# Moving the last eight value rows of a tile into the next round of a one-core encoder layer

## The chip, the cores and the metric

The kernel runs on one core of a Trainium2 chip. The metric is the time of one execution in microseconds (us), as the device measures it. Before the change the median of three runs is 3923.41 us (3916.94 to 3925.06).

## The reference, cut to what matters

One step of a one-layer streaming encoder on 1024 prompt tokens and 64 sample tokens, D = 1024: an input norm, a mixer (an RWKV-7 group and a differential attention group side by side, then `w_out`), a norm, a PEER layer, a last norm. The change touches the PEER layer and the last norm. For each token, product keys choose 8 x 16 = 128 experts:

```python
idx = jnp.take_along_axis(cidx, sel, axis=-1)          # 128 experts per token
gate = jax.nn.softmax(top, axis=-1)
u = jnp.take(u_tab, idx, axis=0)                       # first table, 16384 x 1024
act = gelu(einsum('thed,td->the', u, xb))
vv = jnp.take(v_tab, idx, axis=0)                      # second table, 16384 x 1024
f = einsum('the,thed->td', gate * act, vv)
h = LayerNorm_2(alpha * h + f)
```

## The kernel before

**Segments, tiles, rounds.** The prompt is cut into four segments of 256 tokens with two tiles of 128 each (tiles 0 to 7); the sample is segment 4 with tile 8 of 64. The mixer works by segments, PEER by tiles. Each tile needs 128 gathers of the first table (one for each expert slot: 128 tokens' rows, 512 KB) and 128 of the second (one for each token: its 128 experts' rows, 512 KB; 64 for tile 8). `plan` (271) writes one order for all engines. Round g holds the first-table work of tile g, the second-table work of tile g-1, and a share of the mixer steps of the next segment. Rounds 0 to 7 come from `spread` (224), rounds 8 and 9, with no mixer left, from `alternate` (248). An even round from 2 on begins a segment: its first mixer steps are one input norm for each tile ("tile"), then "lora", "end", "raw". An odd round begins in the middle of a segment: "p1", then "out" of the attention. Each mixer step has a weight for u steps and one for v steps (`cuts`, 199, and `BUDGET`, 196), and `spread` deals the round's 64 u and 64 v steps out by these weights.

**Gathers.** A piece is four gathers. POOL issues all of them in the order of the plan (`u_piece` 760, `v_piece` 769, both through `gather`, 757), a piece at the first of its two steps. There are two rings, each of two pieces: `ring_u` and `ring_v`. Before it writes a place of a ring again, POOL waits until the row there was used: `u_used`, which DVE raises, or `v_summed`, which PE raises. POOL works strictly in order, so a wait for one ring also holds back the other's gathers.

**First table.** DVE multiplies each landed row by the token's state and sums it into `dots` (1461), two rows a step. After the last one ACT applies Gelu (848) and DVE multiplies by the gates into `wgt` (1484).

**Second table.** PE turns the weights (1126), ACT copies them (842) and lays them out in blocks of eight tokens (`spread_block`, 816), and PE multiplies each landed row by its block and adds it in PSUM in `pacc` (1114), a half (512 columns) a step. When all are in, DVE adds `pacc` to the tile's state (1477), which sets `f_read`, and norms it (`layer_norm`, 1422). PE's turn for the next tile writes into `pacc` too and waits for `f_read` (1123).

**Round boundary.** `spread` puts "open" first and "close" last. At "close" g ACT takes Gelu of tile g and the root for the norm of tile g-1; DVE waits for all rows of tile g-1, sums, waits for Gelu, makes the weights, norms tile g-1:

```python
elif kind == "close":
    if g > 0:
        v.wait_ge(S["v_summed"], pieces_before(g) * PIECE)      # 1476
        tl.told(v.scalar_tensor_tensor(x, x, ALPHA, pacc...), S["f_read"])
    if g < len(TILES):
        tl.next(S["gelu_done"])
        v.tensor_tensor(wgt..., dots..., gates...)              # 1484
    if g > 0:
        layer_norm(x, st2, mv2, sd2, ...)                       # 1487
```

At "open" g PE turns the weights of tile g-1 and ACT spreads its first two blocks; POOL waits there for the indices of tile g. The finished tile is stored by POOL behind the fifth second-table piece of the next one (801).

Of the kernel before, what the change touches and what calls it, by code (L numbers as in the profile page):

```python
# [28 lines left out]
ALU = mybir.AluOpType  # L29
# [25 lines left out]
PIECE = 4  # L55
# [168 lines left out]
def spread(g, mixes):  # L224

    left_u = [(q, part) for q in range(u_pieces(g)) for part in range(2)] if g < len(TILES) else []
    left_v = [(q, c) for q in range(v_pieces(g - 1)) for c in range(2)] if g > 0 else []
    n_u, n_v = len(left_u), len(left_v)
    order = [("open", g, None)]
    all_u, all_v = sum(x[1] for x in mixes), sum(x[2] for x in mixes)  # L230
    sum_u = sum_v = 0.0
    for name, free_u, free_v in mixes:
        order.append(("mix", None, name))
        sum_u, sum_v = sum_u + free_u / all_u, sum_v + free_v / all_v
        while True:
            due_u = bool(left_u) and n_u - len(left_u) < round(sum_u * n_u)
            due_v = bool(left_v) and n_v - len(left_v) < round(sum_v * n_v)
            if due_u:
                order.append(("u", g, left_u.pop(0)))
            if due_v:  # L240
                order.append(("v", g - 1, left_v.pop(0)))
            if not due_u and not due_v:
                break
    assert not left_u and not left_v
    return order + [("close", g, None)]


def alternate(g):

    us = [("u", g, (q, part)) for q in range(u_pieces(g)) for part in range(2)] if g < len(TILES) else []  # L250
    vs = [("v", g - 1, (q, c)) for q in range(v_pieces(g - 1)) for c in range(2)]
    out, n = [], BESIDE if us else 0
    for i in range(n):
        out += us[i * len(us) // n:(i + 1) * len(us) // n] + vs[2 * i:2 * i + 2]
    return [("open", g, None)] + out + vs[2 * n:] + [("close", g, None)]
# [15 lines left out]
def plan():  # L271
# [4 lines left out]
    for s in SEGMENTS[:-1]:  # L276
# [3 lines left out]
        for g in rounds:  # L280
# [4 lines left out]
            order += spread(g, mixes[at:end])  # L285
# [35 lines left out]
def build(nc, ins, outs):  # L321
# [3 lines left out]
    with ctx:  # L325
# [420 lines left out]
        def _(pool):  # L746
# [44 lines left out]
            for kind, g, arg in order:  # L791
                if kind == "open" and g < len(TILES):
# [15 lines left out]
        def _(act):  # L808
# [29 lines left out]
            def extra(kind, g):  # L838
# [6 lines left out]
                elif kind == "close":  # L845
                    if g < len(TILES):
                        act.wait_ge(S["u_used"], u_before(g + 1) * PIECE)
                        act.activation(dots[:, 0:u_slots(g)], dots[:, 0:u_slots(g)], ACT.Gelu).then_inc(S["gelu_done"], 1)
                    if g > 0:
                        rows = TILES[g - 1][0].rows  # L850
                        tl.next(S["mv2s"])
                        act.activation(sd2[0:rows, :], mv2[0:rows, 1:2], ACT.Sqrt, bias=eps_ln[0:rows, :]).then_inc(S["sd2s"], 1)
# [547 lines left out]
        def _(v):  # L1400
# [66 lines left out]
            def extra(kind, g):  # L1467
                if kind == "open" and g < len(TILES):
# [3 lines left out]
                elif kind == "close":  # L1472
                    if g > 0:
                        r = slice(0, TILES[g - 1][0].rows)
                        x = h1[r, (g - 1) % 4, :]
                        v.wait_ge(S["v_summed"], pieces_before(g) * PIECE)
                        tl.told(v.scalar_tensor_tensor(x, x, ALPHA, pacc[r, :, :].rearrange("p a n -> p (a n)"), ALU.mult, ALU.add), S["f_read"])  # L1477
                    if g < len(TILES):
                        seg, t = TILES[g]
                        n = u_slots(g)  # L1480
                        tl.next(S["gelu_done"])
                        if g > 0:
                            v.wait_ge(S["weight_turned"], g)
# [317 lines left out]
```

## Time and profile before

| | us |
|---|---|
| median of 3 runs (lowest, highest) | 3923.41 (3916.94, 3925.06) |
| profiled execution, its own time | 3912.64 |
| its span in the trace | 3910.5 |
| busy: PE 2815.8, DVE 2502.7, POOL 2360.7, ACT 659.2 | 72%, 64%, 60%, 17% |
| first-table gathers on POOL, 1088, mean 1.110 | 1208.0 |
| second-table gathers on POOL, 1032, mean 1.058 | 1092.3 |
| bytes moved: 1330.61 MB, of them 1145.45 MB by the gathers' queue | mean 340 GB/s |

The profiled execution is 10.8 us below the median and its span 2.1 us below its own time. A busy share is an average over stages with different limits, so the stretches in the section of rows say more than this table. The DMA share is the mean busy share of the core's 16 DMA engines; where they are never without work the column shows 1.02 or 1.03.

### The profile page before, as it was taken

The numbers are of one execution on the slowest core, as the hardware profiler recorded it, in microseconds if no ns is written. First come the engines' busy times: TensorE is split into PE (matmuls) and PEld (weight loads), VectorE is DVE, ScalarE is ACT, GpSimd is POOL, SyncE is SP. The second block draws the span as 40 slices with busy tenths as digits, with TensorE's granted clock in tenths as the row PEclk, the third lists the DMA queues.
The fourth block names the chain that finished last, engine by engine and source line by source line (L and its number), as shares of the span: only waits on it lengthen the run. The fifth ranks groups of instructions, "written<-read, shape, count | busy, mean of one in ns | idle before, by whom it ended". The sixth has DMA issues, their size and how long they took to land.

```text
span 3910.5 us, 49152 instructions
## 1 busy us (share of the span) xinstructions
PE 2815.8 (72%) x18591; PEld 1495.7 (38%) x18591; DVE 2502.7 (64%) x5849; ACT 659.2 (17%) x1879; POOL 2360.7 (60%) x2194
## 2 busy tenths in 40 slices
PE   6887357887857887768568787876566667586577
PEld 5667335554613444446125444543122222231111
DVE  3436989777795676768856667769655565673411
ACT  3331112331101222201012222100011111000000
POOL 0000356776457777775567767755667777667775
PEclk9998677898978899889789998988778777788799
DMA  3215678999789999998899999998999999999998
GB/s 129 74 38 192 251 263 307 366 397 395 296 311 406 377 399 378 388 408 327 325 366 393 384 382 364 396 381 297 338 402 401 406 383 395 398 378 381 409 397 333
DMA packets 372965, 1330.61 MB, mean 340 GB/s; under 512 B 40348, under 2 KB 75576, under 8 KB 361592
## 3 DMA queue, kind: packets, MB, share of 16 engines
q0 software_dynamic: 314576, 1145.45, 76.0%
q1 hardware_dynamic: 58152, 182.02, 12.4%
q8 instruction: 147, 2.41, 0.2%
q14 instruction: 90, 0.74, 0.0%
HBM read 1315.76 MB, written 11.29 MB: 339 GB/s over the span
## 4 chain that ended last, share of the span: by engine, by line
POOL 26%; DMA 15%; PE 11%; DVE 9%; issue 9%; ACT 1%; DVEq 0%; ACTq 0%
POOL ring_u L757 13%; POOL ring_v L757 13%; DMA ring_v<-in_peer_v,idx_t 8%; PE pacc L1114 6%; DMA ring_u<-in_peer_u,idx 6%; DVE ring_u L1461 2%; PE pm L1075 2%; DMA ring_u<-in_peer_v,idx_t 1%; PE pm L1089 1%; DVE arena L1717 1%; DVE arena L1718 1%; DVE arena L1720 1%; PE pm L1306 1%; DVE arena L1719 1%; PE pm L1320 1%
## 5 line engine op out<-in xcount | busy, mean ns | idle before, releaser
L757 POOL DMA_INDIRECT ring_u<-in_peer_u,idx x1088 | 1208.0, 1110 | 966.2 <-DVE gates L1706 396.1
L1461 DVE CUSTOM_DVE_ANT_0 ring_u<-ring_u,h 128x1024 f32<-128x1024 f32 x1088 | 1300.9, 1225 | 616.1 <-DMA ring_u<-in_peer_u,idx 587.9
L1114 PE MATMUL pacc<-ring_v,spread_w 128*32 128x512 f32 x4128 | 1123.2, 703 | 524.5 <-DMA ring_v<-in_peer_v,idx_t 517.7
L757 POOL DMA_INDIRECT ring_v<-in_peer_v,idx_t x1032 | 1092.3, 1058 | 538.8 <-issue 285.0
L1114 PEld LDWEIGHTS pacc<-ring_v,spread_w 128*32 128x32 f32 x4128 | 181.6, 118 | 1227.2 <-DMA ring_v<-in_peer_v,idx_t 1016.4
L1075 PE MATMUL pm<-hT,wts 128*128 128x256 f32 (+2 forms) x2656 | 520.8, 354 | 10.5 <-DMA wts<-in_sets 6.0
L1075 PEld LDWEIGHTS pm<-hT,wts 128*128 128x128 f32 x2656 | 445.3, 200 | 121.8 <-issue 63.2
L1089 PE MATMUL pm<-arena 64*64 64x64 f32 (+1 forms) x6256 | 324.6, 239 | 94.6 <-DVE arena L1544 36.9
L1089 PEld LDWEIGHTS pm<-arena 64*64 64x64 f32 x6256 | 259.1, 142 | 225.4 <-issue 80.4
L1075 PE MATMUL pm<-wts,hT 128*128 128x384 f32 (+1 forms) x576 | 198.7, 499 | 7.0 <-DMA wts<-in_sets 7.0
L1075 PE MATMUL pm<-wts,mixT 128*128 128x128 f32 (+1 forms) x1152 | 146.8, 282 | 9.9 <-DVEq L543 4.6
L1075 PEld LDWEIGHTS pm<-wts,mixT 128*128 128x128 f32 (+1 forms) x1152 | 138.3, 191 | 27.7 <-issue 24.0
L1075 PEld LDWEIGHTS pm<-wts,hT 128*128 128x128 f32 (+1 forms) x576 | 107.6, 189 | 93.1 <-issue 34.6
L1477 DVE SCALAR_TENSOR_TENSOR h<-h,pacc 128x1024 f32<-128x1024 f32 (+1 forms) x9 | 11.0, 1219 | 206.5 <-PE pacc L1114 206.4
L1716 DVE MAX8 arena<-arena 128x8 f32<-128x128 f32 (+3 forms) x216 | 62.0, 287 | 73.2 <-ACT arena L1039 67.4
L1083 PE MATMUL pm<-block_in,arena 128*128 128x128 f32 (+1 forms) x72 | 15.0, 380 | 119.0 <-DVE arena L1434 119.0
L1094 PE MATMUL pm<-arena,block_in 128*128 128x256 f32 (+1 forms) x360 | 100.3, 398 | 0.0
L1461 DVE DVE_READ_ACCUMULATOR2_ANT dots<- 128x1 f32 x1088 | 88.4, 81 | 0.0
L1615 DVE MEMSET pm<- 64x64 f32 (+1 forms) x48 | 6.2, 130 | 119.4 <-PE pm L1306 119.2
L1083 PE MATMUL pm<-block_in,h 128*128 128x128 f32 (+1 forms) x72 | 16.9, 415 | 90.5 <-DVE h L1434 90.5
L1306 PE MATMUL pm<-arena 64*128 64x512 f32 (+4 forms) x224 | 76.0, 505 | 0.2 <-ACT arena L985 0.2
L1320 PE MATMUL pm<-arena 128*128 128x128 f32 (+2 forms) x328 | 59.7, 340 | 22.2 <-ACT arena L996 20.1
(233 smaller groups left out, 2732.1 us busy)
## 6 DMA issues: line engine op xcount, KB each, us to landing
wts<-in_sets SPq DMA_DIRECT2D x82, 1536.0 KB, 9.3
ring_u<-in_peer_u,idx POOLq DMA_INDIRECT x1088, 7.8
ring_v<-in_peer_v,idx_t POOLq DMA_INDIRECT x1032, 7.9
wts<-in_sets SPq DMA_DIRECT2D x11, 1024.0 KB, 16.9
arena<-in_subkeys SPq DMA_DIRECT2D x5, 1024.0 KB, 12.7
arena<-in_x_prompt SPq DMA_DIRECT2D x8, 512.0 KB, 10.8
out<-arena SPq DMA_DIRECT2D x64, 64.0 KB
out<-h POOLq DMA_DIRECT2D x8, 512.0 KB, 8.0
```

The costliest lines, as they stand in the source:

```text
L757: pool.indirect_dma_start(out=out, out_offset=None, in_=table, in_offset=bass.IndirectOffsetOnAxis(ap=index.bitcast(U32), axis=0)).then_in ...
L1075: x = pe.matmul(out, lhs(k), rhs(k), start=(k == 0), stop=(k == KT - 1 and not more))
L1089: x = pe.matmul(pm[h, bank, col:col + width], lhs[h], rhs[h], start=start, stop=stop, skip_group_check=True)
L1094: pe.matmul(pm[:, bank, 0:w], ident[:, :], old.rearrange("p c n -> p (c n)")[:, 0:w], start=True, stop=False, skip_group_check=True)
L1114: x = pe.matmul(pacc[out, c, :], spread_w[:, blocks % 2, quad, place % EIGHTH, :], row[:, c * 512:(c + 1) * 512], start=(place == 0), stop ...
L1306: x = pe.matmul(pm[0:r, bank, 0:m], qT[hc, sl(s, t)], keysT[hc, n:n + m], start=True, stop=True)
L1320: x = pe.matmul(pm[0:r, 4, 0:P], attT[0:m, b, 0:r], vals[0:m, b, :], start=(b == 0), stop=(b == nb - 1))
L1461: v.tensor_tensor_reduce(ring_u[:, row, :], ring_u[:, row, :], h1[:, g % 4, :], 1.0, 0.0, ALU.mult, ALU.add, dots[:, slot:slot + 1]).then_ ...
L1716: tl.link(v.max(values[:, 0:8], x))
L1717: tl.link(v.max_index(places[:, 0:8], values[:, 0:8], x))
L1718: tl.link(v.match_replace(work, values[:, 0:8], x, LOW))
L1719: tl.link(v.max(values[:, 8:16], work))
```

## The change

"open" is split into "list" (POOL's and DVE's wait for the indices) and "open" (the turn of the weights), "close" into "weigh" (Gelu and the product with the gates) and "sum" (the sum, the root and the norm of a tile). In rounds 1 to 6 the last four v steps of tile g-1 (`BEHIND`: two pieces, eight tokens' rows) are not in the round. They stand in round g+1, dealt over its first two mixer steps (`HEAD`), and behind these steps come "sum" of that tile and "open" for the next. So this holds for tiles 0 to 5 and in rounds 2 to 7; tiles 6, 7 and 8 are summed at the end of rounds 7, 8 and 9 as before, with "weigh" now ahead of "sum". The 60 v steps left are dealt over the mixer steps from the third on. POOL's store, the rings and all counts of instructions stay. Of the diff the removed bodies of `spread` and of two lines of `alternate` are left out:

```diff
--- before.py
+++ after.py
@@ -221,38 +221,57 @@
     return [("ranks", 1, 1), ("first", 1, 2), ("second", 1, 2)]
 
 
-def spread(g, mixes):
...
+def u_steps(g):
+    return [(q, part) for q in range(u_pieces(g)) for part in range(2)]
+
+
+def v_steps(g):
+    return [(q, c) for q in range(v_pieces(g)) for c in range(2)] if g >= 0 else []
+
+
+HEAD = 2
+BEHIND = 2 * HALVES
+
+
+def spread(g, mixes, over):
+
+
+    rows_v = v_steps(g - 1)
+    before, now = (v_steps(g - 2)[-BEHIND:], rows_v[:len(rows_v) - BEHIND]) if over else (v_steps(g - 2)[-BEHIND:], rows_v)
+    order = [("list", g, None)] + ([] if before else [("open", g, None)])
+    parts = [(mixes[:HEAD], g - 2, before), (mixes[HEAD:], g - 1, now)] if before else [(mixes, g - 1, now)]
+    left_u, all_u, sum_u = u_steps(g), sum(x[1] for x in mixes), 0.0
+    n_u = len(left_u)
+    for some, tile, left_v in parts:
+        n_v, all_v, sum_v = len(left_v), sum(x[2] for x in some), 0.0
+        for name, free_u, free_v in some:
+            order.append(("mix", None, name))
+            sum_u, sum_v = sum_u + free_u / all_u, sum_v + free_v / all_v
+            while True:
+                due_u = bool(left_u) and n_u - len(left_u) < round(sum_u * n_u)
+                due_v = bool(left_v) and n_v - len(left_v) < round(sum_v * n_v)
+                if due_u:
+                    order.append(("u", g, left_u.pop(0)))
+                if due_v:
+                    order.append(("v", tile, left_v.pop(0)))
+                if not due_u and not due_v:
+                    break
+        assert not left_v
+        if tile == g - 2:
+            order += [("sum", tile, None), ("open", g, None)]
+    assert not left_u
+    return order + [("weigh", g, None)] + ([] if over or g == 0 else [("sum", g - 1, None)])
 
 
 def alternate(g):
 
...
+    us = [("u", g, x) for x in u_steps(g)] if g < len(TILES) else []
+    vs = [("v", g - 1, x) for x in v_steps(g - 1)]
     out, n = [], BESIDE if us else 0
     for i in range(n):
         out += us[i * len(us) // n:(i + 1) * len(us) // n] + vs[2 * i:2 * i + 2]
-    return [("open", g, None)] + out + vs[2 * n:] + [("close", g, None)]
+    out = [("open", g, None)] + ([("list", g, None)] if us else []) + out + vs[2 * n:]
+    return out + ([("weigh", g, None)] if us else []) + [("sum", g - 1, None)]
 
 
 def ring_homes():
@@ -282,7 +301,7 @@
             while end < len(mixes) and (g == rounds[-1] or half < 2.0 * (FIRST_ROUND if g == 0 else (g - rounds[0] + 1) / s.tiles)):
                 half += share[end]
                 end += 1
-            order += spread(g, mixes[at:end])
+            order += spread(g, mixes[at:end], 0 < g < SEGMENTS[-1].first_tile - 1)
             at = end
     for g in range(SEGMENTS[-1].first_tile, len(TILES) + 1):
         order += alternate(g)
@@ -789,7 +808,7 @@
                 pool.dma_start((y_s if seg.sample else y_p)[0, r, :], h1[0:seg.rows, g % 4, :]).then_inc(S["y_stored"], 16)
 
             for kind, g, arg in order:
-                if kind == "open" and g < len(TILES):
+                if kind == "list":
                     seg, t = TILES[g]
                     pool.wait_ge(S["idx_ready"], g + 1)
                     if folds(g) > 1:
@@ -842,14 +861,13 @@
                     tl.link(act.activation(wgt_t[:, 0:rows], pacc[:, 0, 0:rows], ACT.Copy))
                     spread_block(g - 1, 0)
                     spread_block(g - 1, 1)
-                elif kind == "close":
-                    if g < len(TILES):
-                        act.wait_ge(S["u_used"], u_before(g + 1) * PIECE)
-                        act.activation(dots[:, 0:u_slots(g)], dots[:, 0:u_slots(g)], ACT.Gelu).then_inc(S["gelu_done"], 1)
-                    if g > 0:
-                        rows = TILES[g - 1][0].rows
-                        tl.next(S["mv2s"])
-                        act.activation(sd2[0:rows, :], mv2[0:rows, 1:2], ACT.Sqrt, bias=eps_ln[0:rows, :]).then_inc(S["sd2s"], 1)
+                elif kind == "weigh":
+                    act.wait_ge(S["u_used"], u_before(g + 1) * PIECE)
+                    act.activation(dots[:, 0:u_slots(g)], dots[:, 0:u_slots(g)], ACT.Gelu).then_inc(S["gelu_done"], 1)
+                elif kind == "sum":
+                    rows = TILES[g][0].rows
+                    tl.next(S["mv2s"])
+                    act.activation(sd2[0:rows, :], mv2[0:rows, 1:2], ACT.Sqrt, bias=eps_ln[0:rows, :]).then_inc(S["sd2s"], 1)
 
             def turned(s, t):
 
@@ -1465,26 +1483,24 @@
                 pass
 
             def extra(kind, g):
-                if kind == "open" and g < len(TILES):
+                if kind == "list":
                     if folds(g) > 1:
                         v.wait_ge(S["h1_twin"], 16)
                         v.wait_ge(S["folded"], 1)
-                elif kind == "close":
+                elif kind == "weigh":
+                    seg, t = TILES[g]
+                    n = u_slots(g)
+                    tl.next(S["gelu_done"])
                     if g > 0:
-                        r = slice(0, TILES[g - 1][0].rows)
-                        x = h1[r, (g - 1) % 4, :]
-                        v.wait_ge(S["v_summed"], pieces_before(g) * PIECE)
-                        tl.told(v.scalar_tensor_tensor(x, x, ALPHA, pacc[r, :, :].rearrange("p a n -> p (a n)"), ALU.mult, ALU.add), S["f_read"])
-                    if g < len(TILES):
-                        seg, t = TILES[g]
-                        n = u_slots(g)
-                        tl.next(S["gelu_done"])
-                        if g > 0:
-                            v.wait_ge(S["weight_turned"], g)
-                        v.tensor_tensor(wgt[:, 0:n], dots[:, 0:n], gates[:, seg.n % 2, t, 0:n], ALU.mult).then_inc(S["weight_ready"], 1)
-                        v.wait_ge(S["weight_ready"], g + 1)
-                    if g > 0:
-                        layer_norm(x, st2, mv2, sd2, TILES[g - 1][0].rows, ln2, S["mv2s"], S["sd2s"], S["y_ready"])
+                        v.wait_ge(S["weight_turned"], g)
+                    v.tensor_tensor(wgt[:, 0:n], dots[:, 0:n], gates[:, seg.n % 2, t, 0:n], ALU.mult).then_inc(S["weight_ready"], 1)
+                    v.wait_ge(S["weight_ready"], g + 1)
+                elif kind == "sum":
+                    r = slice(0, TILES[g][0].rows)
+                    x = h1[r, g % 4, :]
+                    v.wait_ge(S["v_summed"], pieces_before(g + 1) * PIECE)
+                    tl.told(v.scalar_tensor_tensor(x, x, ALPHA, pacc[r, :, :].rearrange("p a n -> p (a n)"), ALU.mult, ALU.add), S["f_read"])
+                    layer_norm(x, st2, mv2, sd2, TILES[g][0].rows, ln2, S["mv2s"], S["sd2s"], S["y_ready"])
 
             def mixing(steps):
                 for kind, s, j in steps:
```

## Rows read from the trace of the kernel before

**Rows 1.** The page's 40 slices of 98 us: DMA share in tenths, GB/s moved

```profile
DMA  3215678999789999998899999998999999999998
GB/s 129 74 38 192 251 263 307 366 397 395 296 311 406 377 399 378 388 408 327 325 366 393 384 382 364 396 381 297 338 402 401 406 383 395 398 378 381 409 397 333
```

**Rows 2.** Table by stretches of 25 us; last columns granted clock, DMA share, GB/s

```profile
1475.00:1500.00 25.00, 19.65 (x227) 10.84 (x227) 16.95 (x39) 3.75 (x12) 17.20 (x16) 1.00 1.03 412
...
1550.00:1575.00 25.00, 24.32 (x119) 16.17 (x119) 18.47 (x33) 5.18 (x16) 17.21 (x14) 0.89 0.85 316
...
1850.00:1875.00 25.00, 6.41 (x16) 1.14 (x16) 23.00 (x98) 0.00 (x0) 10.94 (x11) 0.64 0.55 183
...
1975.00:2000.00 25.00, 16.91 (x79) 5.41 (x80) 12.93 (x18) 2.58 (x5) 12.57 (x14) 0.79 0.69 250
...
2800.00:2825.00 25.00, 16.72 (x96) 6.93 (x96) 8.45 (x14) 2.60 (x12) 12.17 (x13) 0.77 0.70 263
```

**Rows 3.** The same table over the three stops of the transfers at segment starts

```profile
1153.00:1172.00 19.00, 8.76 (x49) 3.79 (x50) 16.50 (x24) 2.87 (x6) 4.44 (x4) 0.64 0.34 118
1973.00:1988.00 15.00, 7.56 (x48) 3.51 (x48) 13.64 (x21) 2.78 (x6) 3.99 (x5) 0.69 0.49 179
2799.00:2814.00 15.00, 6.42 (x41) 2.21 (x42) 9.41 (x15) 1.06 (x3) 4.30 (x5) 0.69 0.53 201
```

**Rows 4.** Timeline of POOL: start, us, instruction, idle before and its releaser

```profile
1145.41 1.94 POOL L757 DMA_INDIRECT ring_v<-in_peer_v,idx_t  x1 [0.31 <-issue]
...
1166.47 1.60 POOL L757 DMA_INDIRECT ring_v<-in_peer_v,idx_t  x1 [19.12 <-PE pacc L1114]
...
1170.89 0.93 POOL L757 DMA_INDIRECT ring_v<-in_peer_v,idx_t  x1 [0.30 <-issue]
...
1983.47 1.09 POOL L757 DMA_INDIRECT ring_v<-in_peer_v,idx_t  x1 [10.10 <-PE pacc L1114]
...
2809.11 0.94 POOL L757 DMA_INDIRECT ring_v<-in_peer_v,idx_t  x1 [9.56 <-PE pacc L1114]
```

**Rows 5.** Timeline of DVE at the end of round 1 and the start of round 2

```profile
1147.61 1.22 DVE L1477 SCALAR_TENSOR_TENSOR h<-h,pacc 128x1024 f32<-128x1024 f32 x1
...
1148.86 0.29 DVE L1484 TENSOR_TENSOR wgt<-dots,gates 128x128 f32<-128x128 f32 x1
...
1153.59 1.22 DVE L1434 TENSOR_TENSOR h<-h,ln 128x1024 f32<-128x1024 f32 x1
...
1154.85 1.42 DVE L1426 BATCH_NORM_STATS2 arena<-arena 128x6 f32<-128x512 f32 x2
...
1159.34 1.23 DVE L1434 TENSOR_TENSOR arena<-arena 128x1024 f32<-128x1024 f32 x1
...
1160.59 1.23 DVE L1461 CUSTOM_DVE_ANT_0 ring_u<-ring_u,h 128x1024 f32<-128x1024 f32 x1
```

**Rows 6.** Timeline of PE at the start of round 2

```profile
1160.71 1.94 PE L1083 MATMUL pm<-block_in,arena 128*128 128x128 f32 x8 [10.96 <-DVE arena L1434]
...
1162.58 5.58 PE L1114 MATMUL pacc<-ring_v,spread_w 128*32 128x512 f32 x32
```

**Rows 7.** The sum of a tile: the page's group of line 1477, and one instance

```profile
L1477 DVE SCALAR_TENSOR_TENSOR h<-h,pacc 128x1024 f32<-128x1024 f32 (+1 forms) x9 | 11.0, 1219 | 206.5 <-PE pacc L1114 206.4
...
1965.35 1.22 DVE L1477 SCALAR_TENSOR_TENSOR h<-h,pacc 128x1024 f32<-128x1024 f32 x1 [17.07 <-PE pacc L1114]
```

**Rows 8.** Timeline at the middle of a segment: PE at 1546, POOL at 1565

```profile
1546.74 0.69 PE L1327 MATMUL pm<-block_in,arena 128*128 128x128 f32 x2 [5.75 <-DVE arena L1630]
...
1565.44 1.68 POOL L757 DMA_INDIRECT ring_u<-in_peer_u,idx  x1 [4.13 <-DVE dots L1461]
```

**Rows 9.** Timeline of DVE and POOL at 1969 us, beside a norm

```profile
1969.23 0.81 DVE L1430 TENSOR_SCALAR h<-h,mv,sd 128x1024 f32<-128x1024 f32 x1
...
1969.26 0.93 POOL L757 DMA_INDIRECT ring_v<-in_peer_v,idx_t  x1 [0.30 <-issue]
...
1970.50 1.61 POOL L757 DMA_INDIRECT ring_v<-in_peer_v,idx_t  x1 [0.30 <-issue]
```

More of the change, by code:

```diff
@@ L221, in cuts @@
     return [("ranks", 1, 1), ("first", 1, 2), ("second", 1, 2)]
-def spread(g, mixes):
[L226 to L245, printed above, removed]
+def u_steps(g):
+    return [(q, part) for q in range(u_pieces(g)) for part in range(2)]
@@ L248, in alternate @@
 def alternate(g):
-    us = [("u", g, (q, part)) for q in range(u_pieces(g)) for part in range(2)] if g < len(TILES) else []
-    vs = [("v", g - 1, (q, c)) for q in range(v_pieces(g - 1)) for c in range(2)]
+    us = [("u", g, x) for x in u_steps(g)] if g < len(TILES) else []
+    vs = [("v", g - 1, x) for x in v_steps(g - 1)]
     out, n = [], BESIDE if us else 0
```

## The prediction

> **What bounds the kernel now.** I read the 40 slices first. From the seventh slice to the last but one the DMA engines stand at 7 to 9 tenths, mostly 9, and GB/s near 400; the slices around 1.1, 1.9 and 2.7 ms fall to 296 to 338 [rows 1]. So the kernel is bound by its transfers, with holes. The table of short stretches says how deep: in an ordinary stretch the share is 1.03 at 412 GB/s [rows 2], which is the ceiling here, so one gather of 512 KB costs 0.524 MB / 412 GB/s = 1.27 us there. POOL issues one in 0.93 + 0.30 = 1.24 us [rows 4], hardly faster. The bytes don't change. A gain can only come from holes that close, a loss from holes that open. That is how I add up.
>
> Two kinds of holes show. One lies in the query stage of each segment, bound by DVE: 23.0 us busy of 25, share 0.55 [rows 2]; three of these. The other lies at the start of rounds 2, 4 and 6. Against 1.03 the stretches lack (1.03 - 0.34) / 1.03 x 19 = 12.7, 7.9 and 7.3 us, 27.9 us together [rows 3]. The timeline of POOL says why: it stands 19.12, 10.10 and 9.56 us for a row that PE must free [rows 4]. `ring_v` is full of the next tile's first eight rows. PE can't take them before the sum, the turned weights and the first input norm. DVE does these one after another: sum 1147.61, weights 1148.86, norm of the old tile up to 1154.8, input norm 1154.85 to 1160.57 [rows 5]; then PE transposes, and starts on the rows at 1162.58 [rows 6]. At 1965.35 (and alike at 2791.5) DVE has stood 17.07 us for the last rows before it can begin at all [rows 7]; with the long wait at the end, which the change doesn't touch, that is most of the 206.4 us in the group.
>
> **The change, part by part.** In rounds 2, 4 and 6 the ring holds, at the same moment, the old tile's last eight rows, whose weights are long spread. What frees them is only the input norm.
>
> *Round 2.* DVE ends the u rows at 1147.6 and the weights at 1148.4, input norm (5.7 us [rows 5]) at 1154.1, PE's transposes (1.94) at 1156.1, and 3.9 us after the start of its burst (1162.58 to 1166.47) [rows 4, 6] the first place is free: 1160.0. Before it was 1166.5. In POOL's queue the next piece is now a u piece, not a third v piece; its places are free at 1147.6, so it issues four rows to 1152.6. Four v rows follow to 1165.0, four u rows to 1169.9. The next u piece needs rows that DVE uses behind the sum and the old tile's norm. Last rows summed about 1168 (second input norm to 1162.2, transposes, half the 5.58 us burst), sum 1.22, norm 5.6 (1149.2 to 1154.8), first use 1.2: 1176.0. So POOL stops again for 6.1 us. Closed: 12.7 - 6.1 = 6.6 us.
>
> *Round 4.* Here rows are late, not DVE. DVE doesn't stand at the sum; its first input norm runs in the 17.07 us. POOL's stop of 10.10 us began at 1973.4; now it has three u pieces and a v piece in turn. The last rows are summed about 1980, sum and norm end at 1987, the next u row is used at 1988.3; from 1973.4 POOL has 12 rows x 1.24 = 14.9 us to issue, to 1988.3. No stop: 7.9 us closed.
>
> *Round 6.* One input norm, and the two mixer steps of the head are "tile" and "lora", so seven u steps stand ahead of the sum; nothing holds the u ring: 7.3 us closed. Together 6.6 + 7.9 + 7.3 = **21.8 us gained.**
>
> *What pays for it.* By the plan's arithmetic the v steps run two to four steps behind at the start of a query stage and one more at its end; round 1's topk loses another. So four times one step of two rows, eight rows, leave stretches where DVE sets the pace and the engines idle (0.55), and go to stretches at 1.03. Each costs 1.27 us: **10.2 us lost**. Bounds: nothing, if the query stages shorten with PE's load, to all 24 rows that each pair of rounds shifts out of query, topk and head, 30 us. I take eight because topk in rounds 3 and 5 ends on late rows [rows 7], so there a row less is time saved.
>
> *Odd rounds (3, 5, 7).* Eight rows must now be in and summed within "p1" and "out", where one v step stood. DVE's wait at the sum has the next u row and the RWKV mean queued behind it, PE's wait at "open" the chunk steps; ACT waits for the mean and variance as before. By "state" the count of v steps is equal again. Before, PE stood 5.75 us there for the attention output, which DVE did behind the old tile's norm, and POOL then 4.13 us for a u place [rows 8]. The norm now stands behind "out", over chunk steps that need nothing of DVE. Against it eight rows of 1.24 = 9.9 us to wait for, while POOL has eight rows queued behind them. Bounds a boundary: -5.75 and +9.9 us. I take zero, as both rings are full and the engines have 10 us of work in that wait.
>
> *The rest.* "weigh" ahead of "sum" takes 0.29 us from between the last row and the turned weights [rows 5]; ACT still does the root first, which comes later: nothing. Gelu's and the root's instructions are the same in number. SP's queue isn't passed. POOL's store stays behind the fifth v piece, 12 gathers later: nothing. Rounds 8 and 9 keep their order of gathers: nothing.
>
> Sum: -21.8 + 10.2 = **-11.6 us**. The profiled execution would go from 3912.6 to 3901.0; it lies 10.8 us under the median of the runs, and I forecast the median: 3923.4 - 11.6 = **3911.8 us**, 0.30% faster. About 0.2%, 7.8 us, is what a measurement can tell from no change.
>
> **The rivals.**
> - *The hole only moves (no change).* The old tile's norm stands ahead of the five u steps of "lora" in rounds 2 and 4. For: my own 6.1 us, with round 4 closed to the microsecond. If each even boundary keeps a stop of 6.1 us and round 6 one as well, 27.9 - 18.3 = 9.6 us are gained, 10.2 paid: 3924. Against: in round 6 no norm stands there. Chance 0.23.
> - *Odd boundaries open (slower).* One mechanism: DVE stands at the sum for rows issued late, the u ring isn't emptied, POOL stops behind its next u piece. It decides once the wait outlasts the eight rows queued, 9.9 us. Price: a stop as at an even boundary now, 7.3 us, three times, 21.9: 3911.8 + 21.9 = 3933.7. For: POOL already stops for a u place there [rows 8], and 0.85 over 1550 to 1575 [rows 2]. Against: the count is level by "state". Chance 0.16.
> - *More than I count.* The query stages lose nothing and the 5.75 us of PE [rows 8] halve at three boundaries: 3923.4 - 21.8 - 8.6 = 3893. Chance 0.13.
> - *The norm blocks the gathers.* A moved norm now always runs beside a running stream. If its 0.81 us scaling and its two passes of 1.22 held POOL, six norms would cost 6 x 3.3 = 19.6 us: 3931. Against: beside the scaling a gather took 0.93 as usual, the next 1.61 [rows 9]. Chance 0.04. The Trainium skill, SBUF — State Buffer, "SBUF: two separate sides", has VectorE and GpSimd share a pair of ports by an exclusive lock, in which "the other fully blocks"; beside the scaling the trace shows no such block [rows 9].
> - That the change doesn't do what it says is excluded for tiles 0 to 5 by the plan; tiles 6 and 7 are left as they were, and I count nothing for them.
>
> **How the numbers follow.** Forecast 0.44, within about 6 us either way (3905 to 3918: each stop is known to some 2 us, and the paid rows between 4 and 12). So a sixth of it, 0.08, falls inside 0.2%. Faster: 0.36 + 0.13 = 0.49, and 0.03 from the first rival's lower edge: 0.52. Same: 0.08 + 0.19 = 0.27. Slower: 0.16 + 0.04 + 0.01 = 0.21. The range reaches from the third rival with little beyond, 3889, to the second, 3934.
>
> **What would show it.** Right: POOL's stops at the starts of rounds 4 and 6 fall from 10.10 and 9.56 us to under 3, in round 2 from 19.12 us to two of about 7 and 6; the DMA share over those stretches is over 0.8; DVE's waits of 17 us at the sum become under 8. The query stretches near 0.55 get a little emptier. At odd boundaries a wait of up to 10 us at line 1477's sum with the share still near 1.0. Wrong: stops of 6 us or more in rounds 4 and 6, each costing its length; or shares under 0.8 within 40 us of the start of rounds 3, 5 and 7, which is the slower case.

## The result, and the profile after

Over 20 runs each the kernel before takes 3925.01 us in the median and the changed one **3944.28 us**: ratio 1.0049 (1.0036 to 1.0063). It is 19 us slower, where 11.6 us faster was forecast. The profiled execution after took 3937.26 us, span 3935.5.

The page's slices, as in [rows 1]:

```profile
DMA  3215678999889999998999999998999999999998
GB/s 128 72 39 186 251 265 301 360 386 395 303 323 372 376 376 405 387 400 312 345 355 368 382 384 354 390 378 306 369 389 394 393 396 376 407 378 385 409 397 333
```

Slices 12, 20 and 29, behind the segments' starts, are fuller: 323, 345 and 369 for 311, 325 and 338 GB/s. Slices 9, 13, 15, 19, 21, 22, 25, 30 to 32 and 34 are thinner by 7 to 34 GB/s, and 16, 33 and 35 fuller. So the transfers stand less at the starts and more behind them. The table of stretches, answering [rows 2, 3] (last columns granted clock, DMA share, GB/s):

```profile
1153.00:1172.00 19.00, 10.44 (x59) 5.24 (x60) 15.94 (x23) 3.88 (x9) 6.12 (x7) 0.71 0.69 249
...
1550.00:1575.00 25.00, 19.11 (x95) 9.90 (x95) 15.40 (x24) 3.86 (x18) 18.92 (x19) 0.86 1.02 404
1982.00:1997.00 15.00, 11.44 (x53) 7.42 (x54) 10.93 (x15) 3.48 (x14) 7.94 (x9) 0.77 0.97 386
1995.00:2010.00 15.00, 5.48 (x33) 3.29 (x31) 14.83 (x26) 2.27 (x6) 9.93 (x7) 0.79 0.59 185
...
2791.00:2806.00 15.00, 10.98 (x43) 1.96 (x42) 5.80 (x14) 0.31 (x1) 10.87 (x12) 1.00 1.01 385
```

In rounds 2 and 6 the 0.34 and 0.53 have become 0.69 and 1.01. In round 4 the hole has moved and not closed: 0.97 over 1982 to 1997, but behind it 0.59 and 185 GB/s over 15 us, where before the change it was 0.49 and 179 [rows 3]. Next POOL, against [rows 4]: the stops that are left, and two new ones.

```profile
1164.05 1.09 POOL L776 DMA_INDIRECT ring_v<-in_peer_v,idx_t  x1 [12.10 <-PE pacc L1132]
...
1224.92 0.94 POOL L776 DMA_INDIRECT ring_v<-in_peer_v,idx_t  x1 [12.14 <-PE pacc L1132]
...
1998.24 1.68 POOL L776 DMA_INDIRECT ring_u<-in_peer_u,idx  x1 [5.86 <-DVE dots L1479]
2045.94 0.93 POOL L776 DMA_INDIRECT ring_v<-in_peer_v,idx_t  x1 [13.41 <-PE pacc L1132]
```

The stop of 5.86 us in round 4 has its cause on DVE, where the norm of the old tile stands ahead of the u rows:

```profile
1995.48 1.22 DVE L1452 TENSOR_TENSOR h<-h,ln 128x1024 f32<-128x1024 f32 x1
1996.74 1.23 DVE L1479 CUSTOM_DVE_ANT_0 ring_u<-ring_u,h 128x1024 f32<-128x1024 f32 x1
```

The stops of 12.14 and 13.41 us stand ahead of the fifth piece of the new tile (V.4). Before the change POOL passed that point of the rounds without a stop; its stops of 6.43 and 6.99 us stood four pieces further on (V.8). PE shows what POOL waited for, some 45 us behind the place shown in [rows 6]:

```profile
1200.49 6.16 PE L1132 MATMUL pacc<-ring_v,spread_w 128*32 128x512 f32 x18 [1.40 <-DMA ring_v<-in_peer_v,idx_t]
1206.58 10.63 PE L1093 MATMUL pm<-hT,wts 128*128 128x256 f32 x48
...
1218.34 5.32 PE L1093 MATMUL pm<-wts,hT 128*128 128x384 f32 x16
1223.60 1.07 PE L1132 MATMUL pacc<-ring_v,spread_w 128*32 128x512 f32 x8
```

At 1206.6 PE leaves the rows for "raw" and comes back at 1223.60 for one step. It had done only the first half (columns 0 to 511) of the piece V.2, the third of tile 1. A piece's four rows are given back in its second step, so for 17 us four of the ring's eight places held rows that were half used. The table over the two stretches, the stop and what follows:

```profile
1212.00:1224.00 12.00, 12.00 (x51) 8.04 (x53) 10.54 (x21) 2.31 (x9) 0.78 (x1) 1.00 1.02 413
1224.00:1236.00 12.00, 6.78 (x36) 1.28 (x32) 0.00 (x0) 4.32 (x8) 8.65 (x10) 0.98 0.78 261
```

During POOL's stop the engines still work off what is queued (1.02); the hole comes 12 us later and is only (1.02 - 0.78) / 1.02 x 12 = 2.8 us deep. A stop of POOL is not a hole of its length. By bytes it is deeper, (412 - 261) / 412 x 12 = 4.4 us: in such a stretch the engines count as busy and move less.

DVE, against [rows 5, 7]: the weights, the input norm's wait for ACT and its end, the sums of rounds 2, 3 and 4, and then the page's group of the sum.

```profile
1150.28 0.29 DVE L1496 TENSOR_TENSOR wgt<-dots,gates 128x128 f32<-128x128 f32 x1 [0.38 <-ACT dots L866]
...
1154.11 0.16 DVE L1447 RECIPROCAL arena<-arena 128x1 f32<-128x1 f32 x1 [1.79 <-ACT arena L893]
...
1156.42 1.22 DVE L1452 TENSOR_TENSOR arena<-arena 128x1024 f32<-128x1024 f32 x1
...
1168.74 1.22 DVE L1502 SCALAR_TENSOR_TENSOR h<-h,pacc 128x1024 f32<-128x1024 f32 x1 [0.74 <-PE pacc L1132]
...
1558.30 1.22 DVE L1502 SCALAR_TENSOR_TENSOR h<-h,pacc 128x1024 f32<-128x1024 f32 x1 [8.49 <-PE pacc L1132]
...
1989.82 1.22 DVE L1502 SCALAR_TENSOR_TENSOR h<-h,pacc 128x1024 f32<-128x1024 f32 x1 [3.33 <-PE pacc L1132]
```

```profile
L1502 DVE SCALAR_TENSOR_TENSOR h<-h,pacc 128x1024 f32<-128x1024 f32 (+1 forms) x9 | 11.0, 1220 | 197.6 <-PE pacc L1132 197.6
```

The wait of 17.07 us is down to 3.33, and round 6, where it was 17.14, has none; in round 3 one of 8.49 stands at the sum, while the transfers run at 1.02 beside it.

To compare whole kernels I use one measure, worked out from each trace: of a stretch between two fixed instructions, its length less its bytes at 412 GB/s; call it **lack**. The fixed points are DVE's: the end of topk (the gates), the first operation of "lora", and the group norm that ends the chunk steps of a pair of heads ("first" and "second" below). Sums over segments 2 to 4, us:

| stretch | before | after | even heads | odd heads |
|---|---|---|---|---|
| topk's end to "lora" (the hole) | 41.5 | 27.5 | 28.1 | 40.3 |
| "lora" to the end of the first chunk steps | 13.5 | **34.1** | 16.5 | 5.1 |
| to the end of the second chunk steps | 15.0 | **26.1** | 12.9 | 13.4 |
| from segment 1's "lora" to the last tile's sum | 315 | 335 | 300 | 293 |

The head closed 14 us, and the two stretches behind it opened 31.7. By rounds the first row goes from 14.8, 13.3 and 13.4 us to 12.8, 10.9 and 3.8, so of the 14 us round 2 closed 2.0, round 4 2.4 and round 6 9.6. The last row is not a finding of its own: every kernel moves 1255 MB there, so it is the length of that part less a constant. "Heads" are the moved eight rows; the two last kernels come next. Single profiles scatter: at segment 1's "lora", ahead of which no kernel's order differs, they already lie up to 17 us apart. So verdicts are taken from the ratios, and the lack only tells where.

### The profile page after: what moved, and what is told of

Same layout as the page of the kernel before. It is cut to its first block, busy times and chain, and to the rows that moved or that the text cites. A ratio compares the mean times of both kernels' runs of the same rounds, so it can differ in the third digit from the quotient of the medians.

```text
span 3935.5 us, 49161 instructions
## 1 busy us (share of the span) xinstructions
PE 2827.8 (72%) x18591; PEld 1508.5 (38%) x18591; DVE 2498.1 (63%) x5849; ACT 659.6 (17%) x1879; POOL 2391.3 (61%) x2194
## 4 chain that ended last, share of the span: by engine, by line
POOL 27%; DVE 22%; DMA 21%; PE 19%; issue 9%; ACT 2%; ACTq 0%; PEldq 0%; DVEq 0%; SPq 0%; PEld 0%
POOL ring_u L776 14%; POOL ring_v L776 12%; DMA ring_v<-in_peer_v,idx_t 12%; DMA ring_u<-in_peer_u,idx 8%; PE pacc L1132 6%; DVE ring_u L1479 5%; PE pm L1093 5%; PE pm L1107 3%; DVE arena L1733 2%; DVE arena L1734 2%; DVE arena L1736 2%; PE pm L1112 1%; DVE arena L1735 1%; DVE arena L1732 1%; PE pm L1324 1%
## 5 line engine op out<-in xcount | busy, mean ns | idle before, releaser
L776 POOL DMA_INDIRECT ring_u<-in_peer_u,idx x1088 | 1233.3, 1134 | 971.1 <-DVE gates L1722 400.2
L1479 DVE CUSTOM_DVE_ANT_0 ring_u<-ring_u,h 128x1024 f32<-128x1024 f32 x1088 | 1296.6, 1224 | 589.6 <-DMA ring_u<-in_peer_u,idx 560.6
L1338 PE MATMUL pm<-arena 128*128 128x128 f32 (+2 forms) x328 | 69.1, 380 | 21.5 <-ACT arena L1014 19.6
```

The costliest lines, as they stand in the source:

```text
L776: pool.indirect_dma_start(out=out, out_offset=None, in_=table, in_offset=bass.IndirectOffsetOnAxis(ap=index.bitcast(U32), axis=0)).then_in ...
L1338: x = pe.matmul(pm[0:r, 4, 0:P], attT[0:m, b, 0:r], vals[0:m, b, :], start=(b == 0), stop=(b == nb - 1))
L1479: v.tensor_tensor_reduce(ring_u[:, row, :], ring_u[:, row, :], h1[:, g % 4, :], 1.0, 0.0, ALU.mult, ALU.add, dots[:, slot:slot + 1]).then_ ...
```

## The experiments

The theory after the result: **which half steps the plan puts together** decides, because half-used pieces hold the ring. Rivals were the odd boundaries, the order of weigh and sum, a thinner stream behind the heads, and gathers issued more slowly beside DVE's dots. Every ratio is to the kernel before, measured beside it.

**First, the change taken apart.** In each, `OVER` names the rounds that leave their last eight rows to the next one:

```diff
-    before, now = (v_steps(g - 2)[-BEHIND:], rows_v[:len(rows_v) - BEHIND]) if over else (v_steps(g - 2)[-BEHIND:], rows_v)
+    before = v_steps(g - 2)[-BEHIND:] if g - 1 in OVER else []
+    now = rows_v[:len(rows_v) - BEHIND] if over else rows_v
...
-            order += spread(g, mixes[at:end], 0 < g < SEGMENTS[-1].first_tile - 1)
+            order += spread(g, mixes[at:end], g in OVER)
```

`OVER = ()`, so only the split of "close" into "weigh" and "sum" is left: 

> Only the split of the boundary: weigh ahead of sum and list apart from open, but no row is kept back in any round (the set of rounds that defer is empty). Theory A (the loss comes from the rows that are moved): same as before, ratio 0.999 to 1.001. Rival C (the new order weigh before sum costs by itself): 1.002 or more, that is 8 us or more.

Measured: 0.9990 (0.9976 to 1.0004), nothing.

`OVER = (1, 3, 5)`, heads in rounds 2, 4 and 6: 

> Rows are kept back in rounds 1, 3 and 5 only, so they stand at the heads of rounds 2, 4 and 6 (segment starts). Theory A (the stop at the head is only moved behind it, to the steps end, raw and qkv, where PE is in dense products with the value ring full): ratio 1.000 to 1.003 (0 to +12 us). Rival B (the odd boundaries are what costs, and the even ones gain as forecast): 0.994 to 0.998 (-8 to -22 us).

Measured: 0.9993 (0.9977 to 1.0009), between the two ranges. The holes closed as in the change (lack 28.1) and nothing was won.

`OVER = (2, 4, 6)`, heads in rounds 3, 5 and 7: 

> Rows are kept back in rounds 2, 4 and 6 only, so they stand at the heads of rounds 3, 5 and 7 (middle of a segment). Theory A: the even rounds' own density in the attention part is denser too, so this costs little: 1.000 to 1.003. Rival B: all of the loss and the lost gain sits here, 1.006 or more (+24 us or more).

Measured: **0.9955** (0.9938 to 0.9971), 3901.58 us, faster than both kernels and outside both ranges. The odd boundaries are not what costs.

The even heads, with the next tile's first four v steps put right behind "open": 

> As the kernel with even heads only, and the next tile's first four value steps (8 rows) stand right behind open, ahead of lora, so the rows behind the head are 60 steps and not 64. Theory A (rows that left the head have to be taken while PE is in dense steps): better than the kernel with even heads alone by 4 to 12 us, ratio 0.996 to 1.001. Rival (the head itself is too long for the mixer): no better than it, or worse.

Measured: 0.9997 (0.9985 to 1.0010), no better than the even heads alone, as the rival had it. So 0 for the even heads, -18 us for the odd ones, +19 for both: neither part costs, their combination does, 37 us. Each of these plans also cuts the pieces at other places, and these runs don't separate that from the heads.

**Second, the halves of the pieces.** One half step earlier behind each head:

```diff
-                due_v = bool(left_v) and n_v - len(left_v) < round(sum_v * n_v)
+                due_v = bool(left_v) and n_v - len(left_v) < round(sum_v * n_v) + (AHEAD if tile == g - 1 else 0)
```

> The change, with the steps of the second table behind each head dealt one half step earlier, so that the piece whose first half stood alone ahead of the 'raw' products (V.2) is finished ahead of them. Phase theory: GpSimd's stop ahead of V1.4 in round 2 (12.1 us in the change's profile) and ahead of V3.4 in round 4 (13.4) shrinks below 9 us as it is with even heads alone (8.3, 8.2), and the time falls by at least 8 us from the change: ratio to before at most 1.003. Density theory (60 steps dealt over the same mixes are just thinner than the ring wants, wherever a piece's halves fall): one half step is 1/60 of the stream, the time moves by under 4 us: ratio 1.004 to 1.006. Port theory (rows are issued more slowly beside VectorE's dots): no change either, 1.004 to 1.006, and the mean gather stays at 1134 ns.

Measured: 1.0018 (0.9995 to 1.0040), 12 us better, though the two intervals just overlap. No stop is left ahead of V.4; the next ones, ahead of V.5, are 8.54 us in round 2 and 9.75 in round 4. The gathers' mean went to 1113 ns.

**Row-wise steps**: a step takes two rows over all 1024 columns, instead of four rows over one half, so each row comes free in its own step. The products are the same in number and size.

```diff
-                for k in range(PIECE):
+                for k in range(c * PIECE // 2, (c + 1) * PIECE // 2):
...
-                    x = pe.matmul(pacc[out, c, :], spread_w[:, blocks % 2, quad, place % EIGHTH, :], row[:, c * 512:(c + 1) * 512],
-                                  start=(place == 0), stop=(place == QUAD - 1), skip_group_check=True)
-                    if c == 1:
-                        x.then_inc(S["v_summed"], 1)
+                    for h in range(2):
+                        x = pe.matmul(pacc[out, h, :], spread_w[:, blocks % 2, quad, place % EIGHTH, :], row[:, h * 512:(h + 1) * 512],
+                                      start=(place == 0), stop=(place == QUAD - 1), skip_group_check=True)
+                    x.then_inc(S["v_summed"], 1)
```

In the change: 

> The change, with each step of the second table taking two rows over both halves of the columns instead of four rows over one half, so that rows come free step by step and no half-used piece sits in the ring. TensorE does the same products in number and size. Phase theory: the loss of the change (19 us over before) is for the larger part rows held half used, so the time falls by 10 us or more: ratio to before at most 1.002. Density theory: rows come free on average two rows (about 5 us) sooner, but the count of steps per stage is the same; it gains 0 to 8 us: 1.003 to 1.005. Port theory: no change, 1.005.

Measured: **0.9966** (0.9946 to 0.9986), 32 us better than the change.

In the kernel before: 

> The kernel before, with the same row-wise steps and nothing else. It tells what row-wise freeing is worth without the change: phase theory says before has few such holds in its stream, so little is won: ratio 0.997 to 1.000. If it gains as much as the change does from the same edit (10 us or more, 0.997 or less), the half-used piece is a cost of both kernels and doesn't explain the difference between them.

Measured: 1.0000 (0.9979 to 1.0020).

With odd heads: 

> Heads in rounds 3, 5 and 7 only (3901.6 us, ratio 0.9955 before) with the row-wise steps. If both gains add, the ratio is 0.991 to 0.994; if row-wise freeing only repairs what heads in every round had spoilt, it stays at 0.995 to 0.996.

Measured: 0.9946 (0.9928 to 0.9964); little more than with odd heads alone, so the two gains don't add.

With even heads: 

> Heads in rounds 2, 4 and 6 only (0.9993 before) with the row-wise steps. Phase theory: this kernel holds V1.2 and V3.2 half used for 12 us as well, so it gains like the change did: 0.994 to 0.998. If half-used pieces cost only where heads stand in every round, it stays at 0.998 to 1.000, as the kernel before did (1.000).

Measured: **0.9943** (0.9925 to 0.9961), 20 us better than without the row-wise steps. That it is the giving back here too was not tried.

**Third, was it the freeing or the shorter wait for landings?** The same row-wise products and waits, but all four rows given back in the second step:

```diff
-                    x.then_inc(S["v_summed"], 1)
+                        if c == 1:
+                            x.then_inc(S["v_summed"], 1)
```

In the change: 

> The change with the row-wise products of the run that gave 0.9966, but all four rows of a piece are given back to GpSimd in its second step, as in the change. TensorE does the same products in the same order as there and waits for the same landings. Phase theory (the loss is places held by half-used pieces): the gain of about 32 us is gone for the most part, ratio to before 1.002 to 1.006. Rival (the gain came from TensorE waiting for two rows instead of four before a step): it stays, 0.995 to 0.999.

Measured: **1.0036** (1.0021 to 1.0051). In the kernel before: 

> The kernel before with the row-wise products, the four rows of a piece given back in its second step. If row-wise products and two-row waits cost or bring nothing by themselves, and before's own cuts cost nothing, this is 0.999 to 1.002, as before and as its row-wise form (1.000). If holding costs in every plan, it is 1.003 or more.

Measured: 1.0017 (0.9999 to 1.0034). The order of the products and the landings waited for are the same in both members of each pair; only the giving back differs. It costs (1.0036 - 0.9966) x 3923 = 27 us in the change and 7 us in the kernel before, where the interval reaches nothing. The difference, 20 us, is about the loss of the change. The profiles show it at the piece V.4 in round 2: row-wise POOL stands ahead of its third row, held ahead of its first. The change with row-wise steps, POOL and then the table of stretches:

```profile
1243.70 0.93 POOL L776 DMA_INDIRECT ring_v<-in_peer_v,idx_t  x1 [8.41 <-PE pacc L1132]
```

```profile
1242.00:1254.00 12.00, 11.45 (x44) 3.24 (x41) 0.71 (x2) 4.25 (x8) 8.10 (x9) 1.00 1.03 391
```

The same with the rows held:

```profile
1246.89 0.94 POOL L776 DMA_INDIRECT ring_v<-in_peer_v,idx_t  x1 [13.46 <-PE pacc L1132]
```

```profile
1246.00:1258.00 12.00, 10.09 (x40) 2.27 (x37) 0.23 (x1) 4.29 (x8) 8.67 (x10) 1.00 0.74 249
```

There 5 us more of stop go with a stretch at 0.74 where it was full (1.03). POOL's waits for rows that PE must use add up to 214.9 us row-wise and 259.5 held in the change, 231.8 and 269.2 in the kernel before: 45 and 37 us more of waiting for 27 and 7 us more of time, so their sum doesn't tell the price.

**Fourth, is it that one hold?** In rounds 2 and 4 one half step goes from "qkv" to "end", ahead of "raw":

```diff
+            early = 1 if g in (2, 4) and tile == g - 1 and at == 1 else 0
...
-                due_v = bool(left_v) and n_v - len(left_v) < round(sum_v * n_v)
+                due_v = bool(left_v) and n_v - len(left_v) < round(sum_v * n_v) + early
```

> The change with one half step moved in each of rounds 2 and 4: the second half of piece V.2 of tiles 1 and 3 is dealt to 'end', ahead of the 'raw' products, instead of to 'qkv' behind them; nothing else moves. If those two holds (17 us each by the products' starts, with GpSimd's stops of 12.1 and 13.4 us ahead of V1.4 and V3.4) carry the loss, the two stops shrink by 5 us or more each and the ratio falls to 1.000 to 1.002. If the loss is spread over the many holds of the rounds, the stops in question shrink, others grow, and the ratio stays at 1.003 to 1.006.

Measured: 1.0053 (1.0034 to 1.0072), no better. POOL in that kernel:

```profile
1234.91 0.94 POOL L777 DMA_INDIRECT ring_v<-in_peer_v,idx_t  x1 [3.64 <-PE pacc L1133]
1274.28 0.93 POOL L777 DMA_INDIRECT ring_v<-in_peer_v,idx_t  x1 [5.89 <-PE pacc L1133]
```

The 12.14 us became 3.64 (ahead of V.5) and, 40 us on, 5.89 (V.8); in round 4 the 13.41 became 3.64 and 6.56. The hold that is easiest to see in the profile isn't the cause. That the loss is made up of many smaller ones along the rounds is what is left, and was not shown by itself.

**Fifth, the plan's phase without the change.** The kernel before with every v step dealt one half step earlier (`round(sum_v * n_v) + 1`): 

> The kernel before with its steps of the second table dealt one half step earlier, as the change had it behind its heads (1.0018 from 1.0049). If one half step earlier is worth 12 us by itself (rows come free sooner anywhere), this gives 0.996 to 0.998. If it was worth that only by where the change's pieces had been cut, this is 0.999 to 1.002.

Measured: **1.0061** (1.0038 to 1.0084): 24 us lost with no row moved to another round, and neither of the two ranges held. With row-wise steps as well: 

> The kernel before dealt one half step earlier (1.0061), now with the row-wise steps. Phase theory: the 24 us lost by half a step are places held by pieces cut at another point, and row-wise steps leave no piece half used, so the loss goes: ratio to before 0.997 to 1.001. Density theory (a step earlier makes TensorE take rows that haven't landed, or collides with other work): cutting points don't matter and it stays at 1.004 to 1.007.

Measured: **0.9949** (0.9929 to 0.9968). The same plan is the slowest of all while pieces are held, and 20 us faster than before once rows come free one by one, which is more than the theory had expected.

Does earliness go on paying? The change, row-wise, two half steps earlier behind the heads: 

> The change with row-wise steps (0.9966) and the steps behind each head dealt two half steps earlier. What is left of the interaction, heads in every round 0.9966 against 0.9943 and 0.9946 with heads in every other one: if it is that only 60 steps are dealt behind a head instead of 64, so that too few places come free there (density theory), this brings it to 0.993 to 0.995. If density there isn't it, it stays at 0.996 to 0.998.

Measured: 0.9941 (0.9922 to 0.9959). Four half steps: 

> The change with row-wise steps dealt four half steps earlier behind each head (two gave 0.9941). Earliness theory: more of the same, with less left to fill, 0.991 to 0.995. If TensorE now comes to rows that haven't landed and holds the other engines up, 0.996 or more.

Measured: 1.0012 (0.9996 to 1.0028). The kernel before, row-wise, two half steps earlier: 

> The kernel before, no step of a tile moved behind the next tile's begin, row-wise steps dealt two half steps earlier. Earliness theory (all that is left of the gain is that places come free sooner, wherever it is done): 0.992 to 0.995, as low as the change with the same two edits (0.9941). If the steps beside the next tile's first ones bring something of their own, it is 0.996 to 0.999 (the tile's rows run out two steps sooner, and the stop ahead of the next tile's first rows grows).

Measured: 1.0007 (0.9992 to 1.0022). The last two say that earliness doesn't pay as such. And one half step later (`round(sum_v * n_v) - (1 if sum_v < 0.99 else 0)`): 

> The kernel before, row-wise steps, dealt one half step later instead of earlier (0 gave 1.000, one earlier 0.9949, two earlier 1.0007). Half-step theory: what counts in the row-wise form is whether the plan is shifted by an odd number of half steps, that is how pieces of the two tables alternate in GpSimd's queue (the runs of one kind alone are 101 at an even shift, 84 at an odd one): 0.993 to 0.997. Earliness theory, with its best at one step earlier: later is worse than 0, 1.000 to 1.004.

Measured: **0.9938** (0.9916 to 0.9961), 3895.74 us, the lowest of all, as the sentence on odd shifts had it. In the kernel before, row-wise, the shifts -1, 0, +1 and +2 give 0.9938, 1.0000, 0.9949 and 1.0007: the odd ones are fast, the even ones are not, whether earlier or later. What the parity sets is which pieces of the two tables stand next to each other in POOL's queue. Counted in the plans of the six rounds, 113 pieces of the second table stand alone between two of the first at an even shift, 97 at an odd one. That this alternation is the link was not tried, and the change speaks against so simple a rule: row-wise it has 92 such pieces both unshifted (0.9966) and shifted by two (0.9941), and 89 shifted by four (1.0012).

## Why the prediction was wrong

- **What bounds the kernel: not contradicted.** Stretches at 1.02 and 1.03 are the rule in both kernels. The lack from segment 1's "lora" on (281 at 0.9938, 292 and 294 at 0.9943 and 0.9941, 315 before, 335 in the change, 340 at 1.0061) is no evidence for it, being a length less a constant. Over that part the change takes 19.4 us longer than before. By the share only 2.4 us of it is idle time (against 1.03); for the other 17 the engines count as busy, for the same bytes. So what opened is mostly thin stretches, like 1224 to 1236 with 0.78 at 261 GB/s.
- **Round 2: the hole over 19 us right in size, but it was not the whole hole.** 6.6 us were to close. The stretch of 19 us lacks (1.03 - 0.69) / 1.03 x 19 = 6.3 for 12.7. Up to "lora" only 2.0 us closed, as 1172 to 1192 ran at 0.82. The stops came as 12.10 and 3.25 us, not 7 and 6: the first place came free at 1164.0, not 1160.0. The weights stood at 1150.3, 1.9 us later than counted (the round's topk ended 2.2 us later in this profile), and the input norm then waited 1.79 us for ACT, which I had not; it ended at 1157.6 for 1154.1.
- **Round 4, "No stop: 7.9 us closed": this step failed.** POOL stood 5.86 us on the u ring, and the lack up to "lora" fell by 2.4 us. The twelve rows took 15.1 us (forecast 14.9), and the next u row came free 43.9 us behind topk's end (forecast 42.6). But POOL began with the twelve 23.0 us behind topk's end, for 27.7 in the forecast: I let it start them where its stop had begun before the change.
- **Round 6: right.** 1.01 over the stretch, no stop, and 9.6 us closed up to "lora" for 7.3.
- **The gain of 21.8 us: over-sized.** Up to "lora" 14.0 us were closed, 2.0, 2.4 and 9.6 for 6.6, 7.9 and 7.3.
- **"They go to stretches at 1.03. Each costs 1.27 us: 10.2 us lost": this step failed.** It took the stretches that receive the steps as full, and as staying full. The query and topk stages lost nearly nothing (lack from DVE's first search for the best 16 to topk's end 97.8 before, 99.0 after), while the stretches behind the heads lost 20.6 and 11.1 us: 31.7 for the 10.2 of the sum. I counted steps by stage, and never asked which halves of which pieces fell ahead of PE's long products. The re-dealing of 60 instead of 64 steps had no term in the sum at all. With the rows given back one by one the change is worth 1.0000 - 0.9966 = 0.34% (13 us) against the same edit in the kernel before; forecast were 11.6. The agreement may be chance, as an odd shift of the plan alone brings as much.
- **Odd rounds, "I take zero": the cost doesn't show.** With odd heads alone the kernel gains 18 us; in the change the wait of 8.49 us at the sum of round 3 (6.79 and 9.03 in rounds 5 and 7) lies inside the 9.9 I allowed and was covered (1.02). That the gain is due to those boundaries is not shown: a shift of the plan alone gives as much.
- **"weigh" ahead of "sum", nothing: right** (0.9990). The store and the last rounds: nothing shows against it.
- **The rivals.** "Odd boundaries open" gave 3933.7, the right side and nearly the size, by a mechanism that isn't there: a right number for a wrong reason. "The hole only moves" is nearest to what happened, and in round 4 it happened as written there: the old tile's norm stands ahead of the u steps, and POOL stops for 5.86 us, for 6.1. But that rival priced the kernel at 3924, with the 10.2 us as the only cost. The even heads alone close it to 28.1 us and gain nothing; row-wise, heads in every round lack 21.5 us at the hole and 20.9 behind "lora", an odd shift without heads 38.1 and 3.9. The larger part of the loss stands further on than that rival reached, and not by the norm. "The norm blocks the gathers" is not seen; the dots do something like it (below).
- **The range** (3889 to 3934) had no room for 3944, since no case in it combined a gain that doesn't come with a new loss.

**What stays open.** Which cuts of the rounds make up the 27 us, and why half a step moves the time by 20 to 24 us in either direction while the kernel with heads in every round goes 0.9966, 0.9941, 1.0012. In the row-wise form, kernels with heads (best 0.9941) and without (best 0.9938) end alike, so no value of the heads themselves could be shown.

## What to carry to other kernels

Where two streams are dealt out by rounding, a change that re-deals them must be charged for where the cuts fall: shift the old plan by half a unit first, and the scatter (here +24 us for the one shift in the old form, and -24, -20 and +3 in the row-wise form) tells how much of any result is the change's own. Free a ring's places in the order and at the grain in which they are filled; a step that leaves every row half used holds half of a ring of two pieces. Test a suspected mechanism by that mechanism alone, as the giving back was tested with the products left as they are; and take a suspected stop away by itself before it is called the cause: the one that stood out in the profile went from 12.14 to 3.64 us, and nothing was won.

## What the runs showed of the hardware

Gathers are often issued more slowly beside a run of DVE's dots. POOL in the changed kernel, against [rows 9], and DVE in the same stretch:

```profile
1179.19 1.99 POOL L776 DMA_INDIRECT ring_u<-in_peer_u,idx  x1 [0.30 <-issue]
1181.49 1.99 POOL L776 DMA_INDIRECT ring_u<-in_peer_u,idx  x1 [0.30 <-issue]
...
1191.71 0.93 POOL L776 DMA_INDIRECT ring_v<-in_peer_v,idx_t  x1 [0.30 <-issue]
```

```profile
1180.30 1.22 DVE L1479 CUSTOM_DVE_ANT_0 ring_u<-ring_u,h 128x1024 f32<-128x1024 f32 x1
1181.44 0.08 DVE L1479 DVE_READ_ACCUMULATOR2_ANT dots<- 128x1 f32 x1
1181.44 1.22 DVE L1479 CUSTOM_DVE_ANT_0 ring_u<-ring_u,h 128x1024 f32<-128x1024 f32 x1
```

While DVE works through rows back to back from 1175.7 to 1187, a gather takes 1.99 us instead of 0.93. With the 0.30 between them that is one in 2.29 us, slower than the 1.27 at which the engines move one, and the table of stretches has a hole in it:

```profile
1172.00:1192.00 20.00, 7.40 (x42) 4.98 (x40) 19.14 (x32) 6.03 (x18) 14.31 (x10) 0.81 0.82 269
```

Over the whole changed kernel the median gather takes 0.94 us where no dot runs beside it (1105 gathers) and 1.22 us where dots run beside it for nine tenths of its time or more (490). The longest take 1.99, and a quarter of those beside dots still take 0.96 or less.

The Trainium skill, SBUF — State Buffer, "SBUF: two separate sides", has VectorE and GpSimd share a pair of ports by an exclusive lock: where VectorE's operation has two inputs in SBUF, as a dot has, and GpSimd's reads SBUF, the one that starts first keeps the pair to its end. The trace agrees in that a gather's issue can stretch beside such operations, and shows how far: to 1.99 us, not for the whole run of dots. That the lock is what stretches it was not tried. What a dense run of dots at the segment's start costs in all was not measured by itself; the mean first-table gather is 1134 ns here and 1110 before, 1088 x 0.024 = 26 us more of POOL's time, yet 1113 ns in the shifted change that was 12 us faster and 1124 in the odd shift at 0.9949, so the mean doesn't go with the time.
